# All weight slabs of two mixer layers as two rounded parts with three products, and row lengths as token factors

## What was changed

In both mixers every slab is now cut in two rounded parts and multiplied in three products, as in the other stages. The q, k and v slabs join the common order of cuts, and the feed-forward ahead of a mixer now leaves its normed columns as two parts in `x_hi_lo`. The rounded part of a filler slab is put into a ring slot lent for it; others go into places free at that time. The first two q, k, v slabs are multiplied with the tokens as rows and turned afterwards. The columns of the normed memory and of the mixer's own output are split as well. The first tap of the convolution moves from VectorE to ScalarE. Queries and keys are no longer scaled to unit length; their squared lengths per token are summed into single columns, and the factors go into beta, the decay terms and the floor of the output norm. The data of the mixer are laid out anew; this part of the diff is left out, as are renamed waits.

```diff
+    def lend(self, key, among, until):
+        s = next(n for n in self.order if n in among)
+        self.order.remove(s)
+        self.order.append(s)
+        self.of[key] = (s, 0)
+        before, self.done[s] = self.done[s], until
+        return before
...
+            for i in range(6):
+                plan_cut((("mixer", l), "qkv", i), columns(a["w_in"][l], 2048 + 256 * i))
...
+                own = r[0] == "mixer" or after_mixer and ahead_sp[0] < until(r, 3)
+                fetch(e, key, source, spent(key), range(NFIX if own else NSLOT), ring_left(r) if after_mixer else ())
...
+        MIX_CUTS = [("ab", 0)] + MEM_JOBS + JOB_SLABS + [("w_out", k) for k in range(4)]
+        mem_at, job_at, out_at = (lambda n: 1 + n), (lambda n: 9 + n), (lambda n: 19 + n)
+        MEM_HI = [None, HI_X, HI_L, HI_QK, None, HI_X, None, HI_X]
...
+        def mix_hi(r, key):
+            name, i = key
+            whole = xnT_rounded[:, :, :].rearrange("p k t -> p (k t)")
+            if name == "ab":
+                return m_ab_hi
+            if name in ("mk", "mv"):
+                h = MEM_HI[MEM_JOBS.index(key)]
+                return whole if h is None else w_hi[:, h, :]
+            if name == "w_out":
+                raw_at = 4096 + 12 * TOK
+                return (whole, arena_rounded[:, raw_at:raw_at + SLAB], arena_rounded[:, 0:SLAB], arena_rounded[:, SLAB:2 * SLAB])[i]
+            return w_lo[:, ring.of[(r, key, "hi")][0] if Signal.known else 0, :]
...
+        def mix_cut_hi(e, r, to):
+            for n in range(e.cuts.get(r, 0), to):
+                key = MIX_CUTS[n]
+                hi = mix_hi(r, key)
+                e.wait_ge(*ring.landed((r,) + key))
+                for point in mix_hi_clear(r, key):
+                    e.wait_ge(*point)
+                e.op.copy(hi, ring_t[:, slot_of((r,) + key), 0:hi.shape[1]]).then_inc(hi_cut.step(r, *key), 1)
+            e.cuts[r] = max(to, e.cuts.get(r, 0))
+        def mix_cut_lo(e, r, to):
+            for n in range(e.cuts.get(r, 0), to):
+                key = MIX_CUTS[n]
+                hi, s = mix_hi(r, key), slot_of((r,) + key)
+                size = hi.shape[1]
+                e.wait_ge(*hi_cut.at(r, *key))
+                e.op.tensor_tensor(w_lo[:, s, 0:size], ring_t[:, s, 0:size], hi.bitcast(F32), SUB).then_inc(lo_cut.step(r, *key), 1)
+            e.cuts[r] = max(to, e.cuts.get(r, 0))
+        def mix_lo(r, key):
+            return lo_cut.at(r, *key)
+        def split_T(e, key, w, cut_at, src, after, product, among, until_):
+            b, clear = banks.take(key, among, until_)
+            e.wait_ge(*cut_at)
+            for point in clear + after:
+                e.wait_ge(*point)
+            for j in range(2):
+                for k in range(KD):
+                    m = mm3(e.op, psum[:, b, 256 * j:256 * j + 256], [w[i][:, k, P * j:P * j + P] for i in range(2)],
+                            [src[i][:, k, :] for i in range(2)], k == 0, k == KD - 1)
+            m.then_inc(product.step(*key), 1)
+        def split_N(e, key, w, cut_at, src, after, product, among, until_):
+            b, clear = banks.take(key, among, until_)
+            e.wait_ge(*cut_at)
+            for point in clear + after:
+                e.wait_ge(*point)
+            for t in range(NT):
+                for k in range(KD):
+                    m = mm3(e.op, psum[:, b, 256 * t:256 * t + 256], [src[i][:, k, P * t:P * t + P] for i in range(2)],
+                            [w[i][:, k, :] for i in range(2)], k == 0, k == KD - 1)
+            m.then_inc(product.step(*key), 1)
+        def mix_out(e, r, k, t, between=None):
+            w = mix_parts(r, ("w_out", k))
+            e.wait_ge(*mix_lo(r, ("w_out", k)))
+            for n in range(2):
+                for j in range(2):
+                    m = mm3(e.op, psum[:, 2 * t + n, :], [x_hl[:, 2 * k + j, i, P * t:P * t + P] for i in range(2)],
+                            [w[i][:, j, half(n)] for i in range(2)], k + j == 0, k + j == 4)
+                if k == 3:
+                    m.then_inc(out_product.step(r, k, t, n), 1)
+                elif n:
+                    m.then_inc(out_product.step(r, k, t), 1)
+                if n == 0 and between:
+                    between()
...
             r, product = ("mixer", l), mix_product
             get = lambda name, i: fetch(e, (r, name, i), mix_slab(l, (name, i)), product.at(r, name, i))
+            fetch_cuts(e, until(r, 2))
             get("ab", 0)
-            for i in range(6):
-                get("qkv", i)
-                if i == 0:
-                    for point in all_of(("ffn1", l)):
-                        e.wait_ge(*point)
-                    e.op.dma_start(memv[:, :, :], a["mem"][0].rearrange("(t p) d -> p t d", p=P)).then_inc(memory_landed, 16)
-                if i == 2:
-                    load_post(e, r, a["norm_post"][l, 1])
+            fetch_cuts(e, until(r, 4))
+            for point in all_of(("ffn1", l)):
+                e.wait_ge(*point)
+            e.op.dma_start(memv[:, :, :], a["mem"][0].rearrange("(t p) d -> p t d", p=P)).then_inc(memory_landed, 16)
+            fetch_cuts(e, until(r, 6))
             for job in MEM_JOBS:
                 get(*job)
-            for point_jobs in MIX_JOBS:
-                for name, i in point_jobs:
-                    if name in ("r", "v", "g", "z"):
-                        get(name, i)
+            for job in JOB_SLABS:
+                get(*job)
+                lent[r, job] = ring.lend((r, job, "hi"), range(NFIX), [product.at(r, *job)])
             for k in range(4):
                 fetch(e, (r, "w_out", k), rows(a["w_out"][l], 2 * k), out_spent(r, k))
+            e.wait_ge(*product.at(r, "wT", 1))
...
+            two = [banks.take((r, "rows", t), WORK4, moved("rows", t)) for t in range(NT)]
+            for t, (b, clear) in enumerate(two):
+                for i in range(2):
+                    key = (r, "qkv", i)
+                    e.wait_ge(*lo_cut.at(key))
+                    if t == 0 and i == 1:
+                        turn()
+                    for point in clear:
+                        e.wait_ge(*point)
+                    m = rows_product(e, key, b, 256 * i, t, ready)
+                    if t:
+                        m.then_inc(product.step(*key), 1)
+                    elif i:
+                        m.then_inc(product.step(r, "rows"), 1)
...
+            w = mix_parts(r, ("ab", 0))
+            e.wait_ge(*mix_lo(r, ("ab", 0)))
+            for point in clear:
+                e.wait_ge(*point)
+            for k in range(KD):
+                m = mm3(T, psum[0:16, b, 0:TOK], [w[i][:, k, :] for i in range(2)], [x_hl[:, k, i, :] for i in range(2)], k == 0, k == KD - 1)
+            m.then_inc(product.step(*key), 1)
+            for t in range(NT):
+                columns_tensor(e, (r, "columns", t), m_rows, t, 0, 4, product, WORK4, mix_moved.at(r, "raw", t), moved("rows", t))
...
+                split_T(e, key, cut(key), lo_cut.at(key), x_part, all_ready, product, WORK6, moved("raw", i))
+                if i == 3:
...
+            b, clear = banks.take((r, "lengths"), WORK6, [mix_made.at(r, "lengths")])
             for i in range(4):
-                b, clear = banks.take((r, "lengths", i), WORK6, [mix_made.at(r, "lengths", i)])
                 e.wait_ge(*mix_scaled.at(r, "squares", i))
                 for point in clear:
                     e.wait_ge(*point)
-                T.matmul(psum[:, b, :], C("ones"), m_work[:, i % 2].rearrange("p a b -> p (a b)"), start=True, stop=True).then_inc(product.step(r, "lengths", i), 1)
+                for t in range(NT):
+                    for j in range(2):
+                        c = 8 * t + 2 * i + j
+                        m = T.matmul(psum[:, b, c:c + 1], m_norm[:, i % 2, j, P * t:P * t + P], C("ones")[:, 0:1], start=True, stop=True)
+                m.then_inc(product.step(r, "lengths", i), 1)
...
+                mix_out(e, r, 0, t)
...
+            mix_cut_hi(e, r, 1)
+            cut_hi(e, until(r, 3))
+            for t in range(NT):
+                e.wait_ge(*(product.at(r, "qkv", 1) if t else product.at(r, "rows")))
+                S.copy(m_rows[:, t, :], bank("rows", t)).then_inc(moved.step(r, "rows", t), 1)
+                if t == 0:
+                    cut_hi(e, until(r, 4))
...
+            def first_tap(i):
+                e.wait_ge(*moved.at(r, "raw", max(i, 1)))
+                for c in (2 * i, 2 * i + 1):
+                    S.mul(m_qkv[:, c, :], m_raw[:, c, 0:TOK], tap(c)).then_inc(moved.step(r, "tap", c), 1)
+            first_tap(0)
+            cut_hi(e, until(r, 5))
+            first_tap(1)
...
+                if i > 1:
+                    mix_cut_hi(e, r, mem_at(i - 1))
...
+                        S.copy(memT_part[0][:, four], memT_f[:, four]).then_inc(rows_scaled.step(("memory", l), g, "hi"), 1)
...
+                mix_cut_hi(e, r, (mem_at(7), mem_at(8), job_at(1), job_at(2))[n])
```

(92 more changed lines are left out.)

218 lines of the change are left out of this document (122 added, 96 removed).

## The program it belongs to

```python
def parallel_head_groups(u, cos, sin, w_in, conv_w, ret_log_gamma, a_log, dt_bias, gdn_norm_w, w_out):
    proj = u @ w_in                                   # (256, 1024) @ (1024, 4112)
    rq, rk, rv, rg, qkv, z, a, bl = jnp.split(proj, IN_SPLITS, axis=-1)
    o_ret = retention_group(rq, rk, rv, rg, cos, sin, ret_log_gamma)
    o_gdn = gdn_group(qkv, z, a, bl, conv_w, a_log, dt_bias, gdn_norm_w)
    return jnp.concatenate([o_ret, o_gdn], axis=-1) @ w_out

def gdn_group(qkv, z, a, bl, conv_w, a_log, dt_bias, norm_w):
    qkv = jax.nn.silu(centred_depthwise_conv(qkv, conv_w))      # 5 taps
    q, k, v = jnp.split(qkv, 3, axis=-1)
    l2n = lambda t: t * lax.rsqrt(jnp.sum(t * t, axis=-1, keepdims=True) + NORM_EPS)
    q = l2n(q) * GDN_HEAD_DIM ** -0.5
    k = l2n(k)
    g = -jnp.exp(a_log) * jax.nn.softplus(a + dt_bias)
    beta = jax.nn.sigmoid(bl)
    o = gdn_direction(q, k, v, g[0], beta[0]) + flip(gdn_direction(flip(q, k, v, g[1], beta[1])))
    o = o * lax.rsqrt(jnp.mean(o * o, axis=-1, keepdims=True) + NORM_EPS) * norm_w
    return o * jax.nn.silu(z)

def gdn_direction(q, k, v, g, beta):      # chunked gated delta rule: a triangular solve in each chunk
    ...
def memory_cross_attention(u, mem_n, wq, wk, wv, wo):
    k, v = mem_n @ wk, mem_n @ wv
    ...
```

## Where the time went without the edit

| Stretch (us) | what runs | PE busy | VectorE busy | ScalarE busy | PEclk |
|---|---|---|---|---|---|
| 0 to 1994 | all | 1898.9 (95%) | 1021.7 (51%) | 819.0 (41%) | 0.98 |
| 210 to 335 | first mixer: q, k, v, memory, decays | 120.67 | 65.78 | 39.11 | 0.99 |
| 335 to 440 | first mixer: inverses with filler slabs | 103.51 | 32.39 | 27.92 | 1.00 |
| 470 to 505 | first mixer: after the inverses | 30.93 | 9.36 | 2.94 | 0.90 |
| 996 to 1300 | second mixer, with its edges | 292.34 | 126.50 | 86.80 | 0.99 |

### Profiler output for the unedited kernel

How to read it: one execution, slowest core, us unless ns; L and a number is a source line. 1 busy time by engine, 2 the same in 40 slices (tenths; PEclk the granted TensorE clock), 3 DMA queues, 4 the chain that set the end, 5 groups by cost and what they waited for, 6 DMA issues and landing times.

```text
span 1994.2 us, 25758 instructions
## 1 busy us (share of the span) xinstructions
PE 1898.9 (95%) x10906; PEld 1624.8 (81%) x10906; DVE 1021.7 (51%) x1512; ACT 819.0 (41%) x1250; POOL 216.7 (11%) x207
## 2 busy tenths in 40 slices
PE   6999999999899999999999999889999999888998
PEld 5888888897688888888888889677888888757887
DVE  4676464142556556656455223446665342455654
ACT  5555422141455445544432133246545244225442
POOL 0000015231000000000001432100000021120000
PEclk9999999999999999999999999999999999699999
DMA  9554543411436554655353421335565442015561
GB/s 321 183 190 127 180 131 102 127 43 64 149 113 195 189 190 158 214 187 190 117 161 113 120 85 44 115 117 172 184 188 186 124 149 85 1 54 200 190 190 64
DMA packets 210811, 284.79 MB, mean 143 GB/s; under 512 B 7896, under 2 KB 186249, under 8 KB 210569
## 3 DMA queue, kind: packets, MB, share of 16 engines
q1 hardware_dynamic: 210697, 283.15, 44.5%
HBM read 282.09 MB, written 1.05 MB: 142 GB/s over the span
## 4 chain that ended last, share of the span: by engine, by line
PE 80%; DVE 6%; issue 4%; ACT 3%; POOL 3%; DMA 2%; SPq 1%; POOLq 0%; DVEq 0%; ACTq 0%
PE psum L873 18%; PE psum L1311 9%; PE psum L875 8%; PE psum L457 7%; PE psum L459 7%; PE psum L458 7%; PE psum L1337 6%; PE psum L1246 2%; PE psum L1262 2%; PE psum L1346 2%; PE psum L1325 2%; DVE weights_lo L409 2%; PE psum L872 1%; PE psum L541 1%; PE psum L1251 1%
## 5 line engine op out<-in xcount | busy, mean ns | idle before, releaser
L873 PE MATMUL psum<-x_hi_lo,weights_hi 128*128 128x512 f32 x1504 | 525.2, 398 | 2.6 <-DVE arena L993 2.6
L409 DVE TENSOR_TENSOR weights_lo<-weight_ring,weights_hi 128x2048 fp32r<-128x2048 f32 x180 | 406.7, 2290 | 138.2 <-ACT weights_hi L402 138.0
L875 PE MATMUL psum<-x_hi_lo,weights_lo 128*128 128x256 f32 x1316 | 369.3, 281 | 0.0
L402 ACT CAST weights_hi<-weight_ring 128x2048 fp32r<-128x2048 f32 x180 | 337.0, 1907 | 22.5 <-DVE xnT L1918 10.3
L873 PEld LDWEIGHTS psum<-x_hi_lo,weights_hi 128*128 128x128 f32 x1504 | 273.7, 188 | 56.0 <-DVE weights_lo L409 3.0
L875 PEld LDWEIGHTS psum<-x_hi_lo,weights_lo 128*128 128x128 f32 x1316 | 248.7, 189 | 7.6
L879 ACT COPY arena<-psum 128x256 f32<-128x256 f32 x188 | 69.3, 372 | 296.7 <-PE psum L873 296.1
L457 PE MATMUL psum<-weights_hi,h_hi_lo 128*128 128x512 f32 x480 | 187.7, 391 | 1.1 <-DVE h_hi_lo L2759 1.1
L459 PE MATMUL psum<-weights_hi,h_hi_lo 128*128 128x512 f32 x480 | 186.9, 389 | 0.0
L458 PE MATMUL psum<-weights_lo,h_hi_lo 128*128 128x512 f32 x480 | 186.8, 389 | 0.0
L1311 PE MATMUL psum<-xnT,weight_ring 128*128 128x256 f32 x768 | 170.3, 382 | 2.4 <-ACT arena L1690 2.4
(11 more groups left out here) (440 smaller groups left out, 2804.9 us busy)
## 6 DMA issues: line engine op xcount, KB each, us to landing
weight_ring<-in_ffn_gate SPq DMA_DIRECT2D x44, 1024.0 KB, 5.5
weight_ring<-in_ffn_up SPq DMA_DIRECT2D x44, 1024.0 KB, 5.4
weight_ring<-in_ffn_down SPq DMA_DIRECT2D x44, 1024.0 KB, 4.9
weight_ring<-in_w_in SPq DMA_DIRECT2D x44, 1024.0 KB, 5.8
weight_ring<-in_mlp_w SPq DMA_DIRECT2D x32, 1024.0 KB, 5.5
weight_ring<-in_w_out SPq DMA_DIRECT2D x12, 1024.0 KB, 4.9
weight_ring<-in_xattn_k SPq DMA_DIRECT2D x8, 1024.0 KB, 5.3
weight_ring<-in_xattn_v SPq DMA_DIRECT2D x8, 1024.0 KB, 5.1
```

Source lines behind the costliest of these rows:

```text
L402: e.op.copy(hi_of(key), ring_t[:, slot_of(key), :]).then_inc(hi_cut.step(key), 1)
L409: e.op.tensor_tensor(w_lo[:, slot_of(key), :], ring_t[:, slot_of(key), :], hi_of(key).bitcast(F32), SUB).then_inc(lo_cut.step(key), 1)
L873: m = T.matmul(psum[:, b, :], part(0, k), flat(x_hl[:, k]), start=k == 0, stop=k == KD - 1)
L875: T.matmul(psum[:, b, 256:512], part(1, k), x_hl[:, k, 0, :], start=False, stop=False)
```

## Forecast, written ahead of the run

TensorE was taken to bound the kernel where the change acts; 68 us saved in both mixers, less 12 us lost per mixer, gave about 44 us gained: 1950 us, range 1922 to 1980.

## Timing with the edit

Run time stayed within half a per cent, up by 0.36%.

The changed kernel took 2004.98 us (median of 11; 2002.99 to 2008.68), the kernel before, run beside it, 1998.67 us (median of 11; 1992.23 to 2003.79). The ratio is 1.0036, with a 95% interval of 1.0023 to 1.0049: slightly slower, where 44 us less were forecast.

The account below looks back on a forecast made before the run.

Parts of the forecast that it names:

- What bounds the kernel: In the first mixer TensorE is busy 103.5 of 105 us among the inverses, 120.7 of 125 us ahead; VectorE, ScalarE have room.
- the 60% forecast: With the added cuts VectorE comes to about 60% busy in a mixer, which the average bears.
- The saving on TensorE: Cheaper products in the mixers' slabs: 25, 6 and about 3 us, less turning of rows; 34 us a mixer, 68 us in both.
- The loss: In-order waits at each mixer's start and behind the inverses, with some lower clock after idle time: 12 us lost per mixer.
- a pace of 5.6 us a slab on VectorE: At the mixer's start VectorE needs about 5.6 us a slab (taps 3.25, a cut 2.3) against 5.8 us on TensorE.
- The strongest way to the other side: In-order cuts pace most of 26 large slabs at 8.5 us, not 5.8; loses 70 us and more, about 2005 us; slower 0.07.
- The clock: Some lower clock after idle time in the mixers, counted within the 12 us lost per mixer, with no size of its own.

## Afterwards

### Why the prediction was wrong

**The main cause.** The products became cheaper as forecast, but the rounded parts came too late for them. In the first mixer TensorE stood idle for 42.2 us instead of 12.3, and its products, some of them at the 1.2 GHz level behind the waits, took 280.62 us, where the same products take 270.07 us at a clock of 0.98. These 29.9 and 10.6 us outweigh the 36.8 us that the cheaper products save (306.84 to 270.07 us), and the mixer grew from 319.2 to 322.9 us. Two edits show it. With the split of the memory moved ahead of the eviction of the sixth q, k, v slab, and no work less, the kernel took 1981.87 us instead of 2004.98. With the low parts left out as well, and TensorE's products unchanged in number and form, it took 1950.80 us and the mixer 292.6 us. That this is close to the forecast is chance: that kernel lacks what the low parts add to the result, and 53 us of VectorE's work a mixer (176.2 to 122.9), which the forecast had counted in.

**What bounds the kernel: half right.** The prediction said that TensorE bounds the mixers and that VectorE and ScalarE have room. That was so before (TensorE busy 306.8 of 319.2 us). With the change VectorE's share of the mixer is 55% (176.2 of 322.9 us), about the 60% forecast, and that average was taken as bearable. It is not: every engine runs its own program in order, so TensorE puts no later product into a wait.

**The saving on TensorE: right.** 34 us a mixer, 68 us in all, were forecast from the distances of matmuls. The changed kernel's profile shows TensorE busy 51.2 us less in all, though part of its work ran at the 1.2 GHz level; with the split moved and the low parts left out it was busy 36.8 us less in the first mixer, at the same clock of 0.98 as before.

**The loss: the step that failed.** It was estimated at 12 us a mixer, "with some lower clock". Measured are some 40 us: 29.9 us of additional idle time in the first mixer, and 10.6 us by a clock of 0.92 in place of 0.98. The places were named rightly: the start, where cuts, convolutions and the memory's norm meet, and the stretch behind the inverses. The size was wrong, as a pace of 5.6 us a slab on VectorE was compared with 5.8 on TensorE, and the first parts were not followed through the queues. Ahead of the first memory slab VectorE was not too slow; it stood idle 9.9 us, because on ScalarE the rounded part of the turned memory, possible from 260.9 us, stood behind an eviction that waited for TensorE and was begun at 272.8. TensorE then waited 8.2 us. Moving this split, with no work less, is what took the kernel to 1981.87 us.

**The term left out: the decays and the masks.** Cuts stand inside the loop of the four decays and took 2.3 us and more of VectorE each time, and TensorE waited 7.6 us for the first mask of the inverses. Before, it waited 0.6 us there. With the low parts left out that wait was 3.4 us and the kernel took 1979.97 us. Two things come together: the cuts take VectorE's time from the decays, and GpSimd, which makes the masks, is held up beside a cut; the first mask took 3.31 us instead of 1.26. Moving two of the cuts behind the loop brought only 1.2 us of this wait, since then another GpSimd operation of the chain stood beside a cut and took 3.09 us in place of 1.04. The wait for the output behind the inverses, whose stretch the prediction had named, grew from 2.7 to 4.7 us by the same: a GpSimd operation beside a cut took 3.24 us in place of 1.26.

**The strongest way to the other side.** The rival, that in-order cuts pace most slabs at a steady 8.5 us, gave 2005 us, and 2005 us came, but by luck: the fifth and the sixth q, k, v slab were evicted 5.8 us apart (at 263.84 and 269.60 us). Away from the waits the products ran at full pace; five single waits a mixer, with the half clock behind them, did it.

**The clock.** The prediction named a lower clock after idle time and gave it no size of its own. Behind the waits the matmuls started 0.21 us apart in place of 0.12, and that makes the 10.6 us above: a part of the loss, and a result of the waits. With TensorE kept busy by extra matmuls in the four longest waits the clock of the first mixer rose from 0.92 to 0.96, and the two mixers became 4.1 and 5.7 us shorter. The kernel took 2002.23 us, 2.75 us less; its profiled execution lost 11 us again in the second block, at a clock of 0.82 in place of 0.97; the cause of that stays open. The Trainium skill (TensorE: Matmul & The Clock Gate, Part 1: The HAM clock gate) says that "the default state is throttled, and activity releases the throttle"; the trace agrees, by 0.96 against 0.92 in the mixer.

**What stays open.** With the split moved and the low parts left out TensorE still stands idle 22.6 us in the first mixer, 10 us more than before. Most of it lies at the first mask (3.4 us against 0.6), at the end of the mixer (5.7 against 1.9) and at the turning of the second tile's normed columns near its start (2.2, not inside the mixer before); no run was aimed at these. Also, the first mixer began at 215.17 us instead of 210.84. Of these 4.3 us a new wait of 1.6 us for VectorE in the feed-forward ahead, where the q, k, v slabs are now cut, is due to the change; with the low parts left out that wait was 0.2 us and the mixer began at 211.99 us. The rest is not shown to be: with the split moved as well the wait was 0.3 us and the mixer still began at 215.34 us.

### What to carry to other kernels

When a cheaper product needs operands prepared by other engines, follow the first prepared operand through each queue, and ask at each step what stands ahead of it there and whom that waits for; the busy share of an engine does not answer this. An engine that idles right before it delivers late (9.9 us here) points to order, one that is busy points to load: the first is mended by moving work, the second by taking work away. An instruction that takes longer than its fellows (3.24 us against 1.26) points to what runs beside it on another engine. Read the wait behind the bound engine for every stretch again after the change, since a faster bound engine turns slack of others into waits. And where an edit acts on one stretch, read its worth there: the time of the whole kernel can hide it, as 11 us lost elsewhere did here.

### What the hardware showed that was not expected

A GpSimd operation that starts beside a VectorE subtraction of two SBUF operands ends only behind it. Such a subtraction is the cut that makes a low part. The rows are of the changed kernel. The first is an operation alone, the second the next one beside a cut, the third that cut; then the first mask and its cut, and the operation ahead of the output and its cut:

```profile
322.19 1.04 POOL L2179 TENSOR_TENSOR arena<-arena 128x512 f32<-128x512 f32 x1
323.18 3.08 POOL L2185 TENSOR_TENSOR arena<-arena 128x512 f32<-128x512 f32 x1
322.94 2.44 DVE L1514 TENSOR_TENSOR weights_lo<-weight_ring,xnT_rounded 128x2048 fp32r<-128x2048 f32 x1
349.28 3.31 POOL L1236 TENSOR_TENSOR xnT<-arena,consts 128x512 f32<-128x512 f32 x1
348.29 3.18 DVE L1514 TENSOR_TENSOR weights_lo<-weight_ring,weights_lo 128x2048 fp32r<-128x2048 f32 x1 [0.24 <-ACT weights_lo L1505]
480.52 3.24 POOL L2200 TENSOR_TENSOR arena<-arena 128x512 f32<-128x512 f32 x1 [11.23 <-DVE arena L2111]
480.36 2.29 DVE L1514 TENSOR_TENSOR weights_lo<-weight_ring,arena_rounded 128x2048 fp32r<-128x2048 f32 x1
```

The three end 0.9, 1.1 and 1.1 us behind their cuts, about the time that such an operation takes alone (1.04 and 1.26 us), so they read as waiting for the cut rather than as running slowly. The cut can bear it too: that at 348.29 us took 3.18 us instead of 2.29; a GpSimd operation of 1.04 us started with it. With the low parts left out the operation of the second row took 1.04 us in all its executions, and GpSimd's busy time was 218.2 us in place of 249.6. The Trainium skill (GPSIMD Engine Reference, Specifications) states that GpSimd shares its SBUF interface with VectorE, with contention when a VectorE instruction has two SBUF inputs. The trace agrees: 3.08 against 1.04 us for GpSimd, and 2.44 against 2.29 us for the cut.

Moving the split and leaving out the low parts gained more together than one by one (54 against 23 + 25 us), and the idle time is not the reason. In the first mixer TensorE's idle time fell by 10.0 us with the split moved, by 9.2 us with the low parts left out and by 19.7 us with both, so it adds. Its busy time, with the same products, was 280.6 us in the changed kernel, 280.8 and 278.8 us with one edit, and 270.1 us with both: the half clock, at a granted clock of 0.94 with either edit, went only when both sets of waits had shrunk (0.98).
